# Splitting projection weights on two engines: ScalarE makes the high halves, GpSimd the low ones

### Which function is being tuned?

```python
def _token_mixer(xn, lp, layer, past):
    proj = xn @ lp['w_in']              # 1024 x (q, k, v, xr, gr: 1024 each, then the merge gates)
    q, k, v, xr, gr, gates = ...        # per head h: columns h*128 to h*128+127 of each
    ...
    attn = _diff_attn_prompt(q, k, v, lam)            # prompt; softmax(q1 k1) - lam * softmax(q2 k2)
    attn = _diff_scores(q, k_all, v_all, lam, None)   # samples, with the cache
    y_rnn, new_conv, h_last = _rglru_branch(xr, gr, ...)
```

### Which lines change?

ScalarE makes the high halves of all tiles of the loop and of the first head's step, at fixed places in its order: one after the third exponential, one after the fifth, two after the tanh of the recurrent gates, and one after the copies of the keys. It waits there for the projection that used the old contents and for the tile to land. GpSimd waits for the high half and subtracts. The eight tiles ahead of the first step are split as before.

```diff
+        highs_act = sem("highs_act")
...
                     def tiles(x0, x1):
                         for x in range(x0, x1):
-                            j, _, unit = STEP_ORDER[x]
-                            S.done(pool, unit)
-                            split_tile(pool, 5 * S.h0 + x, S.h * 5 + (8 + x), 5 * S.i + ((8 + 5 * S.h0 + x) // 2 + 1), j)
+                            j, r = STEP_ORDER[x][0], raw[(5 * S.h0 + x) % 2]
+                            pool.wait_ge(highs_act, S.h * 5 + (x + 1))
+                            nc.gpsimd.tensor_tensor(wl[:, :, j, :], r[:, :, :], wh[:, :, j, :].bitcast(F32),
+                                                    ALU.subtract).then_inc(split, 1)
                     tiles(0, 2)
...
+                def highs_of(S, x0, x1):
+                    if S.last:
+                        return
+
+                    def tiles():
+                        for x in range(x0, x1):
+                            j, _, unit = STEP_ORDER[x]
+                            S.done(act, unit)
+                            act.wait_ge(raw_in[(5 * S.h0 + x) % 2], (5 * S.i + ((8 + 5 * S.h0 + x) // 2 + 1)) * 16)
+                            nc.scalar.activation(wh[:, :, j, :], raw[(5 * S.h0 + x) % 2][:, :, :], ACT.Copy) \
+                                .then_inc(highs_act, 1)
+                    if S.h0 == 2 and x0 >= 2:
+                        with act.If(S.i < H // 2 - 2):
+                            tiles()
+                    else:
+                        tiles()
...
                     softmax_exp(S, 2, 2 * P)
+                    highs_of(S, 0, 1)
                     for half in range(2):
...
                     softmax_exp(S, 4, 4 * P)
+                    highs_of(S, 1, 2)
                     act.wait_ge(col_in[par], S.i * 64 + (S.h0 // 2 * 64 + 64))
...
                                              bias=hcol[par][:, c:c + 1], scale=0.5).then_inc(pr_act, 1)
+                    highs_of(S, 2, 4)
                     if not S.last:
                         queries(S)
                     turned(S, 8, wT[1][:, 0:4 * P], 4 * P)
...
                         keys(S)
                     else:
                         S.out(act, "ri1")
+                    highs_of(S, 4, 5)
```

### Where does the old version spend its time?

One profiled execution on the slowest core, in us unless ns is written; L12 is line 12 of the kernel. 1 busy time (PEld: TensorE's weight loads), 2 busy tenths in 40 slices (PEclk: granted clock), 3 DMA queues, 4 the chain that ended last, 5 costly groups with the idle time before them and its releaser, 6 DMA issues. The chain is left out here.

```text
span 1350.1 us, 20865 instructions
## 1 busy us (share of the span) xinstructions
PE 1152.0 (85%) x7096; PEld 980.4 (73%) x7097; DVE 824.8 (61%) x1204; ACT 542.8 (40%) x873; POOL 510.4 (38%) x267
## 2 busy tenths in 40 slices
PE   2898999899899977999899999577989989888970
PEld 1787888788788866999899845355767767776760
DVE  5436888578588767400512111448788889888765
ACT  3123342333324245111100011126767868777752
POOL 4434161433516102655566300023444444434433
PEclk9999999899999988999899999768999999999995
DMA  4362253232514201422522195024995584799936
GB/s 158 83 165 79 60 142 99 68 105 61 158 52 121 72 1 47 140 78 78 187 78 78 57 337 220 16 88 169 362 336 213 185 297 163 260 361 352 354 143 249
DMA packets 185411, 211.63 MB, mean 157 GB/s; under 512 B 12599, under 2 KB 131383, under 8 KB 185350
## 3 DMA queue, kind: packets, MB, share of 16 engines
q1 hardware_dynamic: 176422, 178.26, 40.6%
q0 software_dynamic: 4608, 16.78, 3.6%
q10 hardware_dynamic: 4320, 15.73, 2.9%
HBM read 184.20 MB, written 26.36 MB: 156 GB/s over the span
## 5 line engine op out<-in xcount | busy, mean ns | idle before, releaser
L1759 ACT ACTIVATE ch<-w 128x1024 fp32r<-128x1024 f32 x240 | 252.0, 1059 | 118.4 <-PE bank L1699 97.0
L1823 DVE TENSOR_TENSOR cl<-w,ch 128x1024 fp32r<-128x1024 f32 x180 | 261.1, 1497 | 41.3 <-ACT ch L1759 37.6
L1669 POOL TENSOR_TENSOR cl<-w,ch 128x1024 fp32r<-128x1024 f32 x60 | 154.2, 2570 | 229.1 <-ACT ch L1759 229.0
L167 POOL TENSOR_TENSOR wh<-raw,zcol 128x1024 fp32r<-128x1024 f32 x40 | 78.7, 1968 | 275.3 <-DMA raw<-in_w_in 194.7
L1697 PE MATMUL bank<-ch,xeh 128*128 128x512 f32 x320 | 132.9, 415 | 45.8 <-DVE cl L1823 42.7
L1698 PE MATMUL bank<-cl,xeh 128*128 128x512 f32 x320 | 127.0, 397 | 0.0
L1699 PE MATMUL bank<-ch,xel 128*128 128x512 f32 x320 | 126.9, 397 | 0.0
L591 PE MATMUL bank<-xh,wh 128*128 128x320 f32 x384 | 122.4, 319 | 0.0
L592 PE MATMUL bank<-xl,wh 128*128 128x320 f32 x384 | 119.2, 310 | 0.0
L593 PE MATMUL bank<-xh,wl 128*128 128x320 f32 x384 | 119.1, 310 | 0.0
L1697 PEld LDWEIGHTS bank<-ch,xeh 128*128 128x128 f32 x320 | 61.3, 192 | 71.8 <-DVE cl L1823 55.3
(11 more groups left out here) (277 smaller groups left out, 2686.3 us busy)
## 6 DMA issues: line engine op xcount, KB each, us to landing
w<-in_w SPq DMA_DIRECT2D x64, 1024.0 KB, 15.0
w<-in_w SPq DMA_DIRECT2D x16, 2048.0 KB, 10.1
raw<-in_w_in SPq DMA_DIRECT2D x40, 512.0 KB, 4.5
block_outputs<-yb ACTq DMA_DIRECT2D x21, 512.0 KB, 7.2
kc<-in_cache_k SPq DMA_DIRECT2D x8, 1024.0 KB, 6.7
vc<-in_cache_v SPq DMA_DIRECT2D x8, 1024.0 KB, 5.9
wraw<-in_w_in SPq DMA_DIRECT2D x16, 512.0 KB, 3.8
block_outputs<-zero ACTq DMA_DIRECT2D x9, 512.0 KB, 7.1
```

The costliest lines, as they stand in the source:

```text
L1669: nc.gpsimd.tensor_tensor(cl[:, c % RING5, :, :], S.raw(c), ch[:, c % RING5, :, :].bitcast(F32), ALU.subtract).then_inc(ch_low_pool, 1)
L1759: nc.scalar.activation(ch[:, c % RING5, :, :], S.raw(c), ACT.Copy).then_inc(ch_high, 1)
L1823: nc.vector.tensor_tensor(cl[:, c % RING5, :, :], S.raw(c), ch[:, c % RING5, :, :].bitcast(F32), ALU.subtract).then_inc(ch_low_dve, 1)
```

### How long did it take before?

| | |
|---|---|
| time, median of 3 (range) | 1348.51 us (1347.18 to 1349.4) |
| the profiled execution: time, span | 1351.92 us, 1350.1 us |
| TensorE matmul (PE) busy | 1152.0 us, 85% |
| VectorE (DVE) busy | 824.8 us, 61% |
| ScalarE (ACT) busy | 542.8 us, 40% |
| GpSimd (POOL) busy | 510.4 us, 38% |
| mean granted TensorE clock, share of full | 0.954 |

### What did the forecast say?

TensorE, busiest, was taken to wait on the VectorE-ScalarE softmax chain and ScalarE's PSUM copies. Losses 7 x 1.1 + 7 x 0.8 + 3 x 3.2 + 3 x 1 = 25.9 us, cut to 15, gave 1363.5 us, range 1345 to 1378.

### Did it help?

Slower: a run takes 1.7% more time than it did.

The changed kernel takes 1371.27 us (median of 4, 1369.02 to 1376.1) against 1348.66 us for the kernel before on the same chip: a ratio of 1.017, 95% interval 1.0144 to 1.0196. It is slower by some 23 us. The profiled execution took 1369.02 us, 17.1 us more than the profiled one of before (1351.92 us), so the traces show most of the loss but not all of it.

The account below looks back on a forecast made before the run.

Parts of the forecast that it names:

- No wait of TensorE for the split weights: Eight heads' stage: TensorE waits for the softmax chain and ScalarE's PSUM copies, never the split weights themselves; no size.
- A credit of at most 1.1 us a head for the freed VectorE: Start of a head: VectorE, freed of GpSimd, shortens TensorE's 1.11 us wait for the first combined weights.
- 2.2 us for the combine held by the subtraction: Behind the third exponential: the first subtraction starts ahead of the combine step and can hold it about 2.2 us.
- 0.8 us a head for GR's copy ahead of the tanh: Recurrent gates: ScalarE's copy behind the GR tile's landing pushes four tanh by 0.8 us, in seven heads.
- 3.2 us for Q in three heads and 1 us in three more: End of a head: Q's copy delays the next cache copy 3.2 us; 1 us at the loop's turn.
- The sum, 25.9 us, cut to 15 us because parts would overlap: Whole kernel: priced losses total 25.9 us, taken as 15 us since one late engine hides another.
- The other side, VectorE feeding TensorE so much sooner that the kernel gets faster: Three places a head: most 1.1 us waits vanish, tiles land earlier, about 1338 us; faster had chance 0.2.
- The rival that the copies themselves are the loss: Follow-up runs' rival: ScalarE's 34 us of added copies are the loss, wherever they stand; no chance given.

### Why was the prediction right?

The prediction said 1363.5 us in a range of 1345 to 1378, slower with a chance of 0.72; the kernel took 1371.27 us, 1.017 of before. The direction held, and so did the mechanisms that it priced, in heads 1 to 6. The size was put too low.

**The cause.** The change lost time in two places whose losses add, and gained at a third.

1. GpSimd's subtraction of the XR tile (the first of a head's five weight tiles to be split in its step) now starts right behind ScalarE's copy, just ahead of the second combine step on the way to TensorE. In heads 1 to 6 a VectorE operation on eight numbers took 2.33 to 2.36 us there instead of 0.17 us, and the combine, the turned weights and all that follows came later. TensorE waited 2.6 us for them instead of 0.48, and in four of these heads its clock then fell to half. With ScalarE's copy moved ahead of the second exponential the ratio fell from 1.017 to 1.0058, 15.1 us. With the copy left in place and only the subtraction held back it fell to 1.003. In both of these runs TensorE was 6 to 7 us less busy in the seven heads than in the changed kernel (374.3 and 375.2 us against 381.4, and 373.5 before), so the slower clock is part of what this place cost.
2. ScalarE, which has the copies of queries, keys and cache on TensorE's path in its fixed order, now waits in that order for weight tiles to land: 45.3 us in 19 waits, part of them hidden. With the high halves of K, V and Q given back to GpSimd the ratio was 1.0034, 18.4 us less. With only Q's high half moved behind the next cache copies it was 1.0078, 12.4 us less.
3. With XR's high half moved ahead of the second exponential and K, V and Q given back to GpSimd the ratio was 0.9913. So what is left, the freed VectorE less the GR copy ahead of the tanh, is worth about 11.7 us, and 34.7 us of losses stood against it. They add: 15.1 and 18.4 make 33.5. Over half of the gain is in head 0: of the 8.4 us that the profiled run saves before the last head's step, 4.6 are there.

**Point by point.**

- *No wait of TensorE for the split weights, so less work on GpSimd pays only through VectorE.* Right. GpSimd worked 61 us less, no wait of TensorE for it was there to shorten, and the kernel was slower, as the prediction expected.
- *A credit of at most 1.1 us a head for the freed VectorE.* Right for heads 1 to 6: the third exponential came 1.17 us earlier after the head's start. It left out the third combine of head 0, which had been held, with TensorE waiting 3.08 us; the fifth exponential of that head now came 4.33 us earlier.
- *2.2 us for the combine held by the subtraction.* Right: 5.84 against 3.66 us, 2.18 us a head. The net of the two, put at 1.1 us lost a head, was 1.0 us in heads 1 to 6. The sum took it seven times, head 0 included, where the stretch was 2.97 us before and after and nothing was lost. The price has the hold alone; that the clock falls behind it was not foreseen.
- *0.8 us a head for GR's copy ahead of the tanh.* About right: the stretch up to the first tanh grew by 0.92 us. Its reason was partly wrong. ScalarE waited for this tile once in seven heads (0.59 us in head 1); in the others only the copy itself stood ahead of the tanh.
- *3.2 us for Q in three heads and 1 us in three more.* The mechanism was right, the split between the heads was not. The last stretch grew by 1.25 us in the mean of heads 1 to 6, and by 1.08 to 2.06 us in heads 0 to 5, 9.6 us in all against 12.6 priced. The run with this copy moved gave back 12.4 us, which agrees with either. In head 3 the tile landed 13.6 us after the first tanh (14.7 priced, 16.1 before), and ScalarE, behind K and V, came to it late itself, so it waited 1.82 us.
- *K and V were not priced.* This is a term that the sum lacked, but a small one. ScalarE waited 4.08 and 1.17 us for them in head 3, mostly while TensorE was still at the query products, and the second query copy came 0.44 us behind its product. The stretch up to it grew by 0.39 us a head, 2.8 us in heads 0 to 6. Giving back K, V and Q restored 18.4 us where Q's place alone restored 12.4; how much of the other 6 us is waits and how much the copies of K and V themselves, no run separates.
- *The sum, 25.9 us, cut to 15 us because parts would overlap.* This is the step that was wrong. The losses add, and the sum as it stood was 3 us from the measured 23 us. That closeness is partly luck. In the table's stretches, heads 0 to 6, the terms came to 6.0 us (7.7 priced) for the combine with its credit, 5.5 (5.6) for the tanh and 9.6 (12.6) for Q. K and V brought 2.8 us that were not priced, and head 0 gained 4.4 us that nobody had counted: 19.5 us. So a smaller reduction of the sum was due, by head 0 and by no overlap, and 10.9 us were too much. (The profiled runs differ by 17.1 us, the medians by 23.) The losses lie one behind the other on one chain in each head: first the combine, then the tanh, then the queries, then the next head's cache copies. The rows that the prediction named show no overlap.
- *The other side, VectorE feeding TensorE so much sooner that the kernel gets faster.* It exists, and is what 0.9913 shows, but only without the two new waits.

**The rival that the copies themselves are the loss** (34 us more on ScalarE) falls as the main cause. ScalarE made all 32 copies in the run with Q's moved (1.0078), in the run with XR's moved (1.0058) and in the run with the subtraction held back (1.003). A smaller share can be theirs: GR's copy ahead of the tanh (at most 1.06 us a head) and part of the some 6 us of K and V.

**Left open.** The loop of two heads an iteration turns twice. There TensorE stood 2.86 us before the change without a wait that the profile shows, 3.96 and 3.99 us after it, and 2.6 to 2.8 us with K, V and Q on GpSimd. That is about 1 us at each of two turns, and no run isolates why. Also open is why the clock fell behind the second combine in four of six heads and not in the other two, whose waits were as long.

### What carries over to other kernels?

An operation that is moved to an engine with spare time brings its waits along: ask, for each fixed place in the new engine's order, when the data land there and what stands behind. Ask too when the engine that was relieved will now do the rest of its work, and what shares something with it then; here one more wait on GpSimd was worth 19 us (1.017 to 1.003). A wait that TensorE gains can cost more than its length: look at TensorE's busy time and granted clock too before calling a loss all waits. And when delays follow one another on one chain, add them, and discount only for an overlap that a row shows. Price the first head by its own rows, since what holds in the loop may not hold there.

### What did the runs show of the hardware?

- A running GpSimd subtraction held even a tiny VectorE operation: eight numbers took 2.36 us beside it and 0.17 us without. It did not lengthen a reciprocal (4.15 us beside it and alone) or a reduction from PSUM. The Trainium skill, "SBUF — State Buffer", section "Who interferes with whom", states that GpSimd shares a port pair with VectorE and that, when a VectorE operation needs that pair, whoever issues first has it for the whole instruction. The trace agrees: the operation on eight numbers ended 0.03 us after the subtraction did.
- It works the other way too. In the changed kernel's head 4 the subtraction, started 0.07 us after a VectorE operation of 0.75 us, took 2.92 us (2.34 us at 340.80), and the next VectorE operation, behind it, 3.00 us (0.81 us in the kernel before):

```profile
359.42 0.75 DVE L907 SCALAR_TENSOR_TENSOR ebuf<-ebuf,stat 128x512 f32<-128x512 f32 x1
359.49 2.92 POOL L566 TENSOR_TENSOR wl<-raw,wh 128x1024 fp32r<-128x1024 f32 x1 [16.35 <-ACT wh L819]
360.09 3.00 DVE L998 TENSOR_TENSOR gw<-gr 128x640 f32<-128x640 f32 x1
```

- ScalarE's copies took 1.05 to 1.06 us in all 32 cases, with GpSimd or VectorE at work or not: the copy of V at 306.14 ran beside GpSimd's subtraction of K.
- Behind TensorE's waits of 2.6 us for the second combine the granted clock fell to the 1.2 GHz level in four of six heads, for some 3 to 7 us. With the subtraction moved or held back that wait was 0.47 to 0.49 us in all six heads, and the clock fell behind it in none. Over seven heads of the changed kernel the same 3019 matmuls kept TensorE busy for 381.4 us at a mean granted clock of 0.96, against 373.5 us at 0.98 before.
